# Gate columns of a combined projection by two products instead of three, with their tile, their scans and two transfers moved in the order

## What was changed

The gate tile holds its 16 columns twice. ScalarE rounds the whole tile to its high part as before; VectorE then writes the low part of the 16 columns over the second copy in the same tile. For each of the 8 row blocks TensorE now makes two matmuls in place of three: 32 weight columns (high and low) with the high part of h, and the 16 high columns with the low part of h. The two halves of the result are loaded as separate rows and added by VectorE before the scans (four more loads and four additions in a layer). The other 30 tiles keep three products.

The gate tile moves from place 18 to place 13 of the 31, ahead of the four rotated tiles; the tile that stood at 13 takes place 18. The first load of the gates is still in slot 117; later steps of the scans come one slot later, and VectorE and ScalarE run them at the end of their slot, behind the smoothing. In a slot SyncE issues the store of a dilated block before the loads, and the load of the next weights last.

```diff
-ORDER = ([CT_DILATED + NG * kind + g for g in range(NG) for kind in range(3)] + list(range(CT_Z, CT_Z + 5))
-         + ROTATED + [CT_GATES] + SMOOTHED + [CT_MV, CT_MV + 1, CT_GV] + list(range(CT_Z + 5, CT_Z + 10)))
+ORDER = ([CT_DILATED + NG * kind + g for g in range(NG) for kind in range(3)] + list(range(CT_Z, CT_Z + 4)) + [CT_GATES]
+         + ROTATED + [CT_Z + 4] + SMOOTHED + [CT_MV, CT_MV + 1, CT_GV] + list(range(CT_Z + 5, CT_Z + 10)))
-GATES_AT = ORDER.index(CT_GATES) * NCH + NCH + 3
+GATES_AT = ORDER.index(SMOOTHED[0]) * NCH + 3
+NGATE = 4 * MH
...
@@ sync: load_gates, and a slot
-                    for t, r in ((gi, 0), (gf, MH)):
+                    for t, r in ((gi, 0), (gf, MH), (gi_lo, NGATE), (gf_lo, NGATE + MH)):
...
-                for new in range(3, NCT):
-                    if s == load_slot(new):
-                        load_weights(new)
+                if 0 <= s - DL_FIRST - 1 < NBLK:
+                    store_block(s - DL_FIRST - 1)
...
                 if 0 <= s - DL_FIRST + 4 < NBLK:
                     load_block(s - DL_FIRST + 4)
-                if 0 <= s - DL_FIRST - 1 < NBLK:
-                    store_block(s - DL_FIRST - 1)
...
+                for new in range(3, NCT):
+                    if s == load_slot(new):
+                        load_weights(new)
@@ tensor: chunk
-                for t in rows_:
+                if ORDER[pos] == CT_GATES:
+                    for t in rows_:
+                        pe.matmul(acc[s % 2][0:2 * NGATE, 0:CHUNK], w_hi[u][:, t, 0:2 * NGATE], h_hi[:, t, tok],
+                                  start=(t == 0), stop=False)
+                        mm = pe.matmul(acc[s % 2][0:NGATE, 0:CHUNK], w_hi[u][:, t, 0:NGATE], h_lo[:, t, tok],
+                                       start=False, stop=(t == KT - 1))
+                for t in rows_ if ORDER[pos] != CT_GATES else ():
@@ vector: split, and a new step of the gates
+                if ORDER[pos] == CT_GATES:
+                    low = slice(NGATE, 2 * NGATE)
+                    nc.vector.tensor_tensor(w_hi[u][:, :, low], w[:, :, low], w_hi[u][:, :, low].bitcast(F32), ALU.subtract
+                                            ).then_inc(wlo, 1)
+                    return
...
+            def gate_parts():
+                st = gates
+                past_second_room(dve)
+                dve.wait_ge(g_in, (L + 1) * NIN * DMA)
+                for d in range(2):
+                    st.mark(nc.vector.tensor_tensor(gi[d][:], gi[d][:], gi_lo[d][:], ALU.add))
+                    st.mark(nc.vector.tensor_tensor(gf[d][:], gf[d][:], gf_lo[d][:], ALU.add))
...
-            GATE_STEPS = {3: gate_sums, 6: gate_stabilisers, 9: gate_maxima, 11: gate_carries}
+            GATE_STEPS = {2: gate_parts, 4: gate_sums, 7: gate_stabilisers, 10: gate_maxima, 12: gate_carries}
...
-                if s - GATES_AT in GATE_STEPS:
-                    GATE_STEPS[s - GATES_AT]()
...
                 if chunk_of(SMOOTHED, s - 3) is not None:
                     log_sigmoid(chunk_of(SMOOTHED, s - 3))
+                if s - GATES_AT in GATE_STEPS:
+                    GATE_STEPS[s - GATES_AT]()
@@ host: layout of the weights
-    part["pad"] = np.zeros((D, D_MODEL, P - ng), w.dtype)
+    part["pad"] = np.concatenate([part["gates"], np.zeros((D, D_MODEL, P - 2 * ng), w.dtype)], axis=2)
```

More of the change, by code:

```diff
@@ L311, in project @@
             carries = sbuf(k, room, "gr_carries", [GR, 2])
+            sbuf(k, room, "gr_pad", [GR, 6])
+            gi_lo, gf_lo = both("ilo"), both("flo")
         stage0 = sbuf(k, ctx, "pj_stage", [P, TOK])
@@ L381, in project @@
         block = ctx.enter_context(nc.Block())
-        NA, NV = 14, 32
-        NA1, NV1, NV2, NV3 = 6, 14, 20, 32
-        NIN = 6
+        NA, NV = 14, 36
+        NA1, NV0, NV1, NV2, NV3 = 6, 4, 18, 24, 36
+        NIN = 10
         NFILL = 2
@@ L695, in load_lead_values @@
                 sp.dma_start(v0[:], k.a["tokmaj"][:, 4 * P:4 * P + HD].rearrange("(n p) d -> p n d", p=P)).then_inc(kone_in, DMA)
-            GATE_STEPS = {0: load_gates, 4: store_ends, 5: load_ends, 7: store_stabilisers, 8: load_stabilisers,
-                          12: store_gates, 13: load_decays}
+            GATE_STEPS = {0: load_gates, 5: store_ends, 6: load_ends, 8: store_stabilisers, 9: load_stabilisers,
+                          13: store_gates, 14: load_decays}
             load_rows(0)
@@ L931, in _ @@
                     weigh(weighed)
-                if s == GATES_AT + 14:
+                if s == GATES_AT + 15:
                     turn_gates()
@@ L1041, in gate_logs @@
                 act.wait_ge(g_in, (L + 1) * NIN * DMA)
+                act.wait_ge(sv, L * NV + NV0)
                 for d in range(2):
@@ L1136, in copy_chunk @@
                 nc.scalar.copy(t_out[n % 2][:], ps_t[n % 2][:, 0:CHUNK // P, :]).then_inc(tt_ok, 1)
-            GATE_STEPS = {2: gate_logs, 10: gate_weights}
+            GATE_STEPS = {3: gate_logs, 11: gate_weights}
             act.dma_start(pre_gain[:], k.a["gain_pre"][at(L), :].partition_broadcast(P)).then_inc(gain_in, DMA)
@@ L1251, in output @@
                                         bc_free(den[u][:, 2:4], HD), ALU.mult).then_inc(out_ok, 1)
+            def gate_parts():
[5 more added lines that the diff above has]
+                    st.mark(nc.vector.tensor_tensor(gf[d][:], gf[d][:], gf_lo[d][:], ALU.add))
+                assert st.n == NV0
             def gate_sums():
                 st = gates
-                past_second_room(dve)
+                st.join()
                 st.mark(nc.vector.memset(zero[:], 0.0))
@@ L1258, in gate_sums @@
                 st.mark(nc.vector.memset(m_out[1][:], 0.0))
-                dve.wait_ge(g_in, (L + 1) * NIN * DMA)
                 for d in range(2):
```

## The computation

```python
def trunk(x, ...):                                   # x: 256 tokens, and 2048 tokens; D_MODEL = 1024
    for l in range(DEPTH):                           # DEPTH = 2
        h = rms_norm(x, norm_pre[l])
        y = mixer_layer(h, w_in[l], mlstm_gate_bias[l], ...)
        x = x + rms_norm(y, norm_post[l])

def mixer_layer(h, w_in, gate_bias, ...):
    proj = jnp.matmul(h, w_in)
    (mq, mk, mv, mo, mg, mz, gq, gk, gv, gz, dq, dk, dv, dz) = jnp.split(proj, cuts, axis=-1)
    a = mlstm_mixer(mq, mk, mv, mo, mg + gate_bias, mz, ...)   # mg: 16 columns, 4 gates x 4 heads
    b = gqa_mixer(gq, gk, gv, gz, ...)
    c = dilated_mixer(dq, dk, dv, dz, slopes)
    return jnp.matmul(jnp.concatenate([a, b, c], axis=-1), w_out)
```

## The kernel as it stood

| | kernel before |
|---|---|
| median of the timed runs | 3807.91 us |
| profiled execution, span | 3803.1 us |
| TensorE matmul, busy | 3674.3 us (97%), 20026 matmuls |
| VectorE, busy | 2275.8 us (60%) |
| ScalarE, busy | 2018.3 us (53%) |
| GpSimd, busy | 1252.4 us (33%) |
| 16 DMA engines, mean | 119 GB/s, 450.76 MB |

### Its profile

How to read it: one execution, slowest core, us unless ns; L and a number is a source line. 1 busy time by engine, 2 the same in 40 slices (tenths; PEclk the granted TensorE clock), 3 DMA queues, 4 the chain that set the end, 5 groups by cost and what they waited for, 6 DMA issues and landing times. The chain is left out here.

```text
span 3803.1 us, 56782 instructions
## 1 busy us (share of the span) xinstructions
PE 3674.3 (97%) x20026; PEld 3308.8 (87%) x20026; DVE 2275.8 (60%) x4277; ACT 2018.3 (53%) x4147; POOL 1252.4 (33%) x970
## 2 busy tenths in 40 slices
PE   8999999999999999989989999999999999999998
PEld 8999999999977777767789999999999777777677
DVE  5233335626648888877652333356266588888776
ACT  5233334732248888776552333347222488887764
POOL 0000001003326777765400000110033377777654
PEclk9999999999999999999989999999999999999999
DMA  4444446238741121026444444362387311210364
GB/s 154 139 137 147 146 141 207 83 105 213 206 103 31 34 69 34 28 81 200 139 156 127 125 148 133 124 199 83 103 225 198 99 31 34 72 32 27 92 188 144
DMA packets 560476, 450.76 MB, mean 119 GB/s; under 512 B 179040, under 2 KB 518464, under 8 KB 557120
## 3 DMA queue, kind: packets, MB, share of 16 engines
q1 hardware_dynamic: 559904, 446.07, 39.6%
q10 hardware_dynamic: 288, 1.05, 0.1%
HBM read 301.25 MB, written 136.32 MB: 115 GB/s over the span
## 5 line engine op out<-in xcount | busy, mean ns | idle before, releaser
L786 PE MATMUL pj_acc<-h_hi,pj_whi 128*128 128x384 f32 x2976 | 1035.2, 348 | 4.2 <-DVE h_lo L1220 4.2
L786 PE MATMUL pj_acc<-h_hi,pj_wlo 128*128 128x384 f32 x2976 | 999.0, 336 | 0.0
L786 PE MATMUL pj_acc<-h_lo,pj_whi 128*128 128x384 f32 x2976 | 998.7, 336 | 0.0
L2220 POOL TENSOR_TENSOR ga_plo<-ga_prob,ga_phi 128x512 fp32r<-128x512 f32 (+1 forms) x594 | 773.6, 1315 | 425.3 <-ACT ga_prob L2148 409.2
L2253 DVE TENSOR_REDUCE pl_mx<-ga_ps_x 128x1 f32<-128x512 f32 (+1 forms) x760 | 511.7, 680 | 140.3 <-PE ga_ps_x L2076 127.8
L786 PEld LDWEIGHTS pj_acc<-h_hi,pj_whi 128*128 128x128 f32 x2976 | 562.4, 189 | 11.3 <-DVE h_lo L1220 4.8
L786 PEld LDWEIGHTS pj_acc<-h_lo,pj_whi 128*128 128x128 f32 x2976 | 562.2, 189 | 6.7
L2146 ACT ACTIVATE ga_phi<-ga_ps_s 128x512 fp32r<-128x512 f32 (+1 forms) x792 | 470.3, 594 | 181.7 <-PE ga_ps_s L2093 175.8
L786 PEld LDWEIGHTS pj_acc<-h_hi,pj_wlo 128*128 128x128 f32 x2976 | 561.2, 189 | 0.0
L2148 ACT ACTIVATE ga_prob<-ga_ps_s 128x512 f32<-128x512 f32 (+1 forms) x792 | 466.5, 589 | 21.8 <-DVE ga_plo L2220 17.9
L1505 POOL TENSOR_TENSOR rq_sw<-rq_sw,rq_trig 128x384 f32<-128x384 f32 x48 | 52.5, 1094 | 1232.4 <-DMA rq_sw<-pj_ring 1232.4
(11 more groups left out here) (231 smaller groups left out, 6563.8 us busy)
## 6 DMA issues: line engine op xcount, KB each, us to landing
pj_w<-in_w_in SPq DMA_DIRECT2D x62, 512.0 KB, 3.7
dl_kv<-dil_kv SPq DMA_DIRECT2D x108, 256.0 KB, 3.1
ml_qk<-mqk SPq DMA_DIRECT2D x72, 384.0 KB, 3.6
proj<-pj_ring SPq DMA_DIRECT2D x132, 192.0 KB, 3.0
fi_z<-proj SPq DMA_DIRECT2D x36, 640.0 KB
rq_trig<-in_trig SPq DMA_DIRECT2D x48, 384.0 KB, 4.0
gqk<-rq_parts SPq DMA_DIRECT2D x48, 384.0 KB, 3.6
ml_kv<-tokmaj SPq DMA_DIRECT2D x72, 256.0 KB, 4.2
```

The costliest lines, as they stand in the source:

```text
L786: mm = pe.matmul(acc[s % 2][:, 0:CHUNK], wt[u][:, t, :], ht[:, t, tok], start=(t == 0 and i == 0), stop=(t == KT - 1 and i == 2))
L2220: vector.tensor_tensor(p_lo[r][:, 0:w], prob[f % 2][:, 0:w], p_hi[r][:, 0:w].bitcast(F32), ALU.subtract).then_inc(sem, 1)
```

## Forecast, written ahead of the run

TensorE was taken to bound the projection; 3807.9 - 16.6 (fewer matmuls) - 2.6 (smoothing wait) + 1.0 (more waiting) = 3789.7 us, predicted as 3790 us with a range of 3782 to 3799 us.

## Timing with the edit

The edit saved 0.83% of the run time.

The changed kernel took 3773.44 us, the median of four runs (3772.72 to 3775.32), beside 3806.45 us for the kernel before (four runs, 3803.6 to 3809.33). The ratio is 0.9917, with a 95% interval of 0.9904 to 0.9929: it is 33.0 us faster.

What follows compares the result with a forecast made beforehand.

Steps and rivals of the forecast that it cites:

- The gate tile's matmuls: Projection on TensorE, gate tile: 96 matmuls removed over two layers at 0.173 us each, a gain of 16.6 us.
- narrower weights give nothing: Gate tile's matmuls on TensorE: the remaining ones still stream 384 tokens, so narrower weights were given no gain.
- The order of the transfers: SyncE's list in a slot: the new order of transfers was claimed to cost nothing on the path.
- The 1 us allowed for waiting in the shorter gate slots: Gate slots shrinking from 4.2 to 2.8 us, where the last dilated blocks hang: 1 us allowed for more TensorE waiting.
- The scans behind the smoothing: Window where gate scans begin: TensorE's 1.3 us wait for the smoothing's output goes, 2.6 us back over both layers.
- The scans holding up VectorE's evictions: Five gate steps delay the next slot's eviction: 41.6 us added, time 3833 us; slower by over 0.2% had chance 0.03.

## Looking back

### Why the prediction was right in direction and wrong in size

The kernel became 33.0 us faster, from 3806.45 to 3773.44 us, where 18 us had been forecast. **The main cause is 96 fewer matmuls on a TensorE that bounds the projection, 16.8 us. Most of the rest was missed: some 11 us come from one move in SyncE's list, the load of the next weights behind the slot's other transfers (10.4 us when that move was made alone, 12.8 us together with the move of the dilated blocks' store).**

**The gate tile's matmuls, forecast 16.6 us: right.** The prediction took a third of one tile's matmuls away, 48 in each of two layers, at the pace of 0.173 us read from their starts and not at their recorded 0.33 us. The six gate slots went from 27.31 to 18.90 us in each layer, 16.8 us together, and with three products put back in the changed kernel they took 27.31 us again, and the kernel 3787.05 us. It was also right that narrower weights give nothing: with 32 and 16 weight columns the weight loads fell from 189 to 108 and 94 ns, and the matmuls kept a distance of 0.174 us. The Trainium skill states, on its page "TensorE: Matmul & The Clock Gate" under "LDWEIGHTS (loading the stationary operand)", that the time of a weight load goes with its columns, and under "Step-by-step: what each phase is for" that a matmul takes one cycle for each column that streams through. The traces agree in that fewer columns load sooner while the matmuls' distance stays; the load's time did not shrink in proportion.

**The order of the transfers, forecast to cost nothing on the path and so put at nothing in the sum: this step failed.** The prediction never asked what the old order already cost. Moving the weights' load alone, on the kernel before, took it from 3802.10 to 3791.75 us (ratio 0.9972, interval 0.9962 to 0.9983); together with the move of the block's store ahead of the loads the gain was 12.8 us (0.9967, 0.9954 to 0.9979). That is most of the 16.6 us by which the forecast was too high. The store's move adds nothing that can be measured: without it the changed kernel took 3773.75 us.

The mechanism starts with a wait in an in-order list. Before it issues the load, SyncE waits for VectorE's split of the weights that the load overwrites: 126.2 us in 23 waits between 180 and 1100 us, up to 9.1 us each. With the weights at the head of the list, every other transfer of the slot stood behind that wait. With them last, the waits sum to 17.8 us and hold up nothing of their slot. TensorE stalled twice in the kernel before: in slots 37 and 55 of layer 0, which start at 217.6 and 337.8 us, while blocks of the dilated attention are worked on beside the projection. SyncE's issues ahead of the first stall (start, duration, engine, line):

```profile
210.08 0.32 SPq L546 DMA_DIRECT2D dil_kv<-pj_ring  x1
215.37 0.33 SPq L524 DMA_DIRECT2D pj_w<-in_w_in  x1
215.75 0.53 SPq L722 DMA_DIRECT2D dil_q<-zeros  x1
216.37 3.96 SPq L571 DMA_DIRECT2D dl_q<-dil_q  x1
220.38 0.67 SPq L572 DMA_DIRECT2D dl_kv<-dil_kv  x1
221.09 0.47 SPq L573 DMA_DIRECT2D dl_dist<-in_dil_dist  x1
221.60 0.43 SPq L577 DMA_DIRECT2D dil_out<-dl_out  x1
```

and in the changed kernel, the same slot:

```profile
212.58 0.32 SPq L580 DMA_DIRECT2D dil_out<-dl_out  x1
212.94 0.95 SPq L724 DMA_DIRECT2D dil_q<-zeros  x1
213.99 3.64 SPq L574 DMA_DIRECT2D dl_q<-dil_q  x1
217.68 1.06 SPq L575 DMA_DIRECT2D dl_kv<-dil_kv  x1
218.78 0.47 SPq L576 DMA_DIRECT2D dl_dist<-in_dil_dist  x1
219.29 0.44 SPq L527 DMA_DIRECT2D pj_w<-in_w_in  x1
219.77 0.43 SPq L580 DMA_DIRECT2D dil_out<-dl_out  x1
```

The zero fill of this slot (dil_q<-zeros, issued at 215.75 and 212.94 us) exists in layer 0 alone, and the issue behind it takes 3.96 us instead of some 0.4 us. Ahead of both, SyncE had waited 5.0 us for the split. Wait and long issue together put the block's store at 221.60 us, where it is at 212.58 in the changed kernel. It takes both: with the store put back behind the loads but the weights left last, the issue behind the zero fill was long too, 6.28 us, yet the store came at 218.14 us and TensorE did not stall. The stalls show only in layer 0, and only in slots 37 and 55: in the slots before these two, 36 and 54, a large zero fill stands right behind a load of weights. What follows it in the kernel before, on VectorE and TensorE:

```profile
224.72 0.16 DVE L1243 TENSOR_TENSOR dl_out<-dl_lnd,dl_nmax 128x2 f32<-128x2 f32 x1 [6.63 <-DMA dil_out<-dl_out]
224.83 0.29 DVE L1250 TENSOR_TENSOR dl_out<-dl_ps_o,dl_den 128x128 f32<-128x128 f32 x1
...
225.27 1.08 PE L828 MATMUL dl_ps_o<-dl_v_t,dl_pt 128*128 128x64 f32 x8 [1.86 <-DVE dl_out L1250]
```

VectorE waited 6.63 us for the store and TensorE 1.86 us for VectorE. VectorE went on 3.1 us after the store's issue, and the stores of this kernel between 180 and 560 us landed 1.6 to 4.4 us after theirs: the store was issued late, not carried slowly. Slots 37 and 55 lost 3.9 us by this and the slots behind them 3.2 us to a lower clock, 7.1 us together.

Another 4.1 us came from slots 157 to 180, where the loads of the mLSTM steps stand behind the weights' load. TensorE's wait for one of them in layer 0 of the kernel before:

```profile
PE dl_ps_s L863 <- DMA ml_mb<-gate_M: 2.4, 2, 1.4
```

It is 2.6 us in layer 1; in the changed kernel there is none in layer 0 and 0.7 us in layer 1, and it is 3.5 and 2.3 us with the weights' load put back to the head of the changed kernel's list. So the place of the weights' load is the cause here too. How much of it is SyncE's wait, 2.3 us in slot 162, and how much the traffic of the 512 KB of weights ahead of these loads, was not separated. By the traces the stalls, the lower clock and these slots are 11.2 us, between the 10.4 and the 12.8 us that were timed. The stalls were seen in one profiled execution of the kernel before.

**The 1 us allowed for waiting in the shorter gate slots: the row was read wrongly.** TensorE's two waits for the dilated output, 3.5 us in all, were taken as waits of the last dilated blocks, where the gate slots shrink. They were the stalls of slots 37 and 55 and had nothing to do with the gate tile; their start times would have said so. In the changed kernel the gate slots have no such wait. The suspicion had a core: with the weights' load put back to the head of the list, slot 79 did stall, by 1.83 us in layer 0 and 2.02 in layer 1, and the kernel took 3788.87 us, 15.4 us above the changed kernel, which was timed in another set of runs. In the traces taken, the short gate slots ran without this stall only where the weights come last.

**The scans behind the smoothing, forecast 2.6 us: the mechanism right, the size less.** TensorE's wait of 1.3 us for the smoothing went, and slot 121 fell by 1.5 us in each layer. But slots 132 and 134 grew by 1.3 us in layer 0 and 0.9 in layer 1, and with slot 131 a little shorter 1.5 us remained for both layers together. Part of that growth is a late eviction:

```profile
PE pj_acc L795 <- DVE pj_ring L1225: 0.7, 1, 0.7
```

At the end of slot 134 TensorE waits 0.7 us in layer 0, and 0.4 us in layer 1, for VectorE to empty the PSUM bank. VectorE had waited 4.31 us for ScalarE, and ScalarE 4.88 us for a store of smoothed columns to land; why that store was late was not traced. With the scans ahead of the smoothing again the 1.33 us wait was back, the wait at slot 134 was gone, and the kernel took 3774.46 us, which the time alone doesn't tell from the changed kernel.

**The scans holding up VectorE's evictions, 41.6 us if it came: it did not.** None of the slots 119 to 130, in which VectorE runs its five gate steps, became longer by 0.1 us or more.

**What is left.** The start of the projection was 0.6 us slower and the attention and finish stages 2.5 us faster, with no change of the code there. Among the six other kernels, which share that code too, the attention and finish took from 833.60 to 835.44 us in layer 0 and from 814.84 to 816.20 us in layer 1. The changed kernel's 832.76 us lies just below the first range, so most of this may be the spread of single traces, and no cause was found for it. The parts that have a cause, 16.8, 11.2 and 1.5 us, make 29.5 of the 33.0 us. The kernel before spreads more than that gap: 3796.71 to 3809.33 us in 25 runs, with a median of 3806.45 us in the set timed beside the changed kernel and of 3803.19 and 3802.10 us in the two later sets.

### What to carry to other kernels

Read what the order of an in-order queue costs before you change it: sum the queue's own waits by the semaphore that ended them, and look at what stands behind each in the list. The total alone is not the cost: in the changed kernel SyncE waits 163.9 us between 180 and 1100 us for VectorE's output before it stores a block, now at the head of the slot, and the kernel is as fast as with that store further back. A transfer that has to wait for a buffer to come free belongs behind those that others wait for, as long as its own data still come in time. A wait in a list of totals isn't placed until its start time is known; and where one engine is full all the time, matmuls taken away are worth their distance from start to start, here 0.173 us, not their recorded duration of 0.33 us.

### What the runs showed of the hardware

A short stall of TensorE was followed by a lower clock. In the kernel before, the 1.86 us wait that ended at 225.27 us was followed, by the trace's record of the clock, by 3.4 us at half of the full clock, that is at 1.2 GHz, from 226.9 to 230.3 us; between the stall and this stretch TensorE worked on at the full clock. The window that holds it (length, busy of TensorE, weight loads, VectorE, ScalarE and GpSimd, granted clock, DMA share, GB/s):

```profile
226.00:230.50 4.50, 4.50 (x20) 4.48 (x19) 1.29 (x4) 1.85 (x6) 0.00 (x0) 0.62 0.82 195
```

20 matmuls of all kinds in 4.5 us, with TensorE busy all the time: the clock can't be seen in the busy share. The slot behind the stall took 8.07 us instead of 6.47, so the lower clock cost 1.6 us on top of a stall of 2.1 us. It did not follow each stall. With the weights' load at the head, the wait of 2.02 us in layer 1 was followed by a stretch in which the narrow matmuls of the gate tile started 0.32 us apart and lasted 0.52 us:

```profile
2386.24 0.52 PE L791 MATMUL pj_acc<-h_lo,pj_whi 128*16 128x384 f32 x1
...
2386.56 0.52 PE L789 MATMUL pj_acc<-h_hi,pj_whi 128*32 128x384 f32 x1
```

while the wait of 1.83 us at the same slot of layer 0 was followed by none. The Trainium skill describes such a fall on its page "TensorE: Matmul & The Clock Gate" under "HAM oscillation — how this bites in real kernels": a wait for data of about 3 to 5 us between groups of matmuls lets the clock fall, and the next group starts at the lower one. The traces here agree in the fall to the lower clock, but show it after shorter waits, of 1.86 and 2.02 us, and not after the one of 1.83 us, so for a single stall of this length it can't be counted on.

The issue of a transfer can itself take SyncE microseconds. In slot 36 the load of a block's queries took 3.96 us to issue behind a zero fill in the kernel before, and 3.64 us in the changed one. In the kernel before, two slots later and without a zero fill, the same load took 0.38 us:

```profile
228.63 0.38 SPq L571 DMA_DIRECT2D dl_q<-dil_q  x1
```

In that time nothing behind it in the list can start. What in the zero fill makes the next issue so long was not tried.
